# Transposing attention rows and weights by transfers instead of TensorE in a hybrid decoder layer

**Profiler page.** The page is one execution under the profiler, slowest core; times in us unless marked ns, Lnnn a source line. Parts: engine busy times, 40 slices in busy tenths (PEclk is TensorE's granted clock), DMA queues, the critical chain, the costliest instruction groups (busy, mean ns, idle before and its releaser), DMA issues.

```text
span 929.9 us, 13515 instructions; the slowest of 8 cores (921.2 to 929.9 us)
## 1 busy us (share of the span) xinstructions
PE 850.5 (91%) x4640; PEld 424.6 (46%) x4640; DVE 465.6 (50%) x711; ACT 324.9 (35%) x605; POOL 81.3 (9%) x72
## 2 busy tenths in 40 slices
PE   1878999969988899998899999999999999999990
PEld 1334694434447355554444444444444444444440
DVE  2458466778675577776344232323233333334544
ACT  2653135656763434444421211111111111125662
POOL 3036003326010000000000000100000000000000
PEclk9979959979999999999999999999999999999996
DMA  9862622005999200000930000190000900001122
GB/s 174 204 219 31 106 40 53 1 1 85 189 179 164 65 1 1 1 24 1 142 63 1 1 1 1 20 151 1 1 0 1 162 8 1 1 22 69 73 87 113
DMA packets 28465, 57.15 MB, mean 61 GB/s; under 512 B 1360, under 2 KB 13648, under 8 KB 28144
## 3 DMA queue, kind: packets, MB, share of 16 engines
q0 software_dynamic: 22032, 34.11, 23.8%
q1 hardware_dynamic: 6368, 22.17, 7.1%
HBM read 82.01 MB, written 8.39 MB: 97 GB/s over the span
## 4 chain that ended last, share of the span: by engine, by line
PE 79%; DVE 6%; DMA 5%; ACT 5%; issue 4%; POOL 1%; DVEq 0%; SPq 0%; ACTq 0%; POOLq 0%
PE psB L442 37%; PE psA L442 34%; DMA sb_w_glu<-w_in 3%; PE psB L451 2%; DMA sb_h<-x 2%; ACT sb_junk L791 1%; DVE sb_h L1310 1%; PE psA L655 1%; PE psB L553 1%; PE psA L553 1%; PE psB L554 1%; PE psA L554 1%; PE psB L655 1%; DVE sb_t L1299 1%; DVE sb_hs L1095 1%
## 5 line engine op out<-in xcount | busy, mean ns | idle before, releaser
L1310 DVE TENSOR_TENSOR sb_h<-psB,sb_h 128x512 f32<-128x512 f32 x111 | 75.6, 689 | 57.9 <-PE psB L442 57.8
L791 ACT ACTIVATE sb_junk<-sb_h 128x1024 bf16<-128x1024 f32 x64 | 67.6, 1056 | 74.4 <-DVE sb_h L1310 60.0
L442 PE MATMUL psA<-sb_hnT,sb_wg 128*128 128x512 bf16 x352 | 83.8, 381 | 3.4 <-ACT sb_hnT L1024 3.4
L442 PE MATMUL psA<-sb_wd,sb_hmid 128*128 128x512 bf16 x357 | 85.4, 379 | 1.1 <-DVE sb_hmid L1459 1.1
L1459 DVE TENSOR_TENSOR sb_hmid<-psB,sb_sg 128x512 bf16<-128x512 f32 x44 | 30.4, 691 | 107.6 <-PE psB L442 104.8
L442 PE MATMUL psA<-sb_hnT,sb_wu 128*128 128x512 bf16 x352 | 84.2, 383 | 0.0
L1459 DVE TENSOR_TENSOR sb_hmid<-psA,sb_sg 128x512 bf16<-128x512 f32 x44 | 30.4, 691 | 106.6 <-PE psA L442 105.5
L442 PE MATMUL psB<-sb_hnT,sb_wg 128*128 128x512 bf16 x352 | 83.2, 379 | 0.0
L442 PE MATMUL psB<-sb_hnT,sb_wu 128*128 128x512 bf16 x352 | 83.1, 379 | 0.0
L442 PE MATMUL psB<-sb_wd,sb_hmid 128*128 128x512 bf16 x347 | 82.7, 379 | 0.0
L1048 ACT ACTIVATE sb_sg<-psA 128x512 f32<-128x512 f32 x44 | 26.3, 598 | 158.4 <-PE psA L442 158.4
(11 more groups left out here) (167 smaller groups left out, 1124.1 us busy)
## 6 DMA issues: line engine op xcount, KB each, us to landing
sb_h<-x SPq DMA_DIRECT2D x16, 512.0 KB, 11.7
out<-sb_yb SPq DMA_DIRECT2D x16, 512.0 KB, 2.6
sb_wg<-ffn_w_gate_up POOLq DMA_DIRECT2D x2, 1536.0 KB, 16.1
sb_wu<-ffn_w_gate_up POOLq DMA_DIRECT2D x2, 1536.0 KB, 25.1
sb_wd<-ffn_w_down POOLq DMA_DIRECT2D x2, 1536.0 KB, 31.6
sb_wg<-ffn_w_gate_up POOLq DMA_DIRECT2D x2, 1280.0 KB, 13.0
sb_wu<-ffn_w_gate_up POOLq DMA_DIRECT2D x2, 1280.0 KB, 19.4
sb_wd<-ffn_w_down POOLq DMA_DIRECT2D x2, 1280.0 KB, 24.7
```

The costliest lines, as they stand in the source:

```text
L442: i = pe.matmul(out, lhsT=l, rhs=r, start=(j == 0), stop=(j == m - 1))
L791: i = act.activation(out=junk[:], in_=k.h[:, g, :], func=AF.Square, accum_out=k.stat_t[:, si, g:g + 1])
L1310: i = dve.tensor_tensor(out=k.h[:, g, hf * 512:(hf + 1) * 512], in0=b.f32(), in1=k.h[:, g, hf * 512:(hf + 1) * 512], op=ALU.add)
```

**Starting point.**

| | before |
|---|---|
| median of three runs | 930.78 us (929.52 to 931.88) |
| the profiled execution's time | 930.98 us |
| its span (slowest core) | 929.9 us; cores 921.2 to 929.9 us |
| TensorE matmuls busy | 850.5 us, 91% |
| VectorE busy | 465.6 us, 50% |
| ScalarE busy | 324.9 us, 35% |
| SyncE's and ScalarE's hardware queue (q1) | 6368 packets, 22.17 MB, 7.1% of 16 engines' span |
| chain that ended last | PE 79%, DVE 6%, DMA 5%, ACT 5%, issue 4% |

**Reference program.**

```python
h = x + concat(conv_out, gm_out) @ w_out                     # stage 1
h = h + cross_attention(rmsnorm(h, norm_xa_g), mn, wq, wkv, wo)   # stage 2
h = h + swiglu(rmsnorm(h, norm_ffn_g), w_gate_up, w_down)    # stage 3
return rmsnorm(h, final_norm_g)

def cross_attention(hn, mn, wq, wkv, wo):       # 4 heads of 256
    q = hn @ wq;  k, v = split(mn @ wkv)
    p = softmax(q @ k.T * 256 ** -0.5)          # per head, over 256 memory tokens
    return (p @ v) @ wo

def swiglu(hn, w_gate_up, w_down):              # hidden 2816
    g, u = split(hn @ w_gate_up)
    return (silu(g) * u) @ w_down
```

**Patch.** Transposes of the rows of stages 2 and 3 and of the softmax weights are no longer done by TensorE. SyncE issues one transposing transfer from SBUF to SBUF for each 128x1024 bf16 tile, 256 KB, 48 in all, in a fixed order on its queue. The reader waits for the transfer's semaphore, four of which take turns for rows and two for weights. The copies by VectorE and ScalarE go. `output` gets four PSUM banks in place of two.

```diff
+def rows_landed(eng, k, n):
+    eng.wait_ge(k.tr_hs[n % 4], 16 * (n // 4 + 1))
+
+def weights_landed(eng, k, g):
+    eng.wait_ge(k.tr_P[g % 2], 16 * (g // 2 + 1))
...
-    k.rs, k.ro, k.rt = Ring(k.banks[0:4]), Ring(k.banks[4:6]), Ring(k.banks[6:8])
-    k.rb = Ring(k.banks[4:8])
+    k.rs, k.ro, k.rb = Ring(k.banks[0:4]), Ring(k.banks[4:8]), Ring(k.banks[4:8])
...
     # SyncE
+    def rows_transposed2(g):
+        sp.wait_ge(k.hs.sem, k.hs.count(1, g))
+        if g >= 4:
+            for hf in range(2):
+                b, n = k.rs.find("S", g - 4, hf)
+                sp.wait_ge(b.full, n + 1)
+        sp.dma_start_transpose(out=k.hnT2[g % 4][:], in_=k.hs2[(g + 2) % 4][:]).then_inc(k.tr_hs[g % 4], 16)
+
+    def rows_transposed3(g):
+        sp.wait_ge(k.hs.sem, k.hs.count(2, g))
+        sp.dma_start_transpose(out=k.hnT3[:, :, g * 128:(g + 1) * 128],
+                               in_=k.hs3[(g + 2) % 4][:]).then_inc(k.tr_hs[g % 4], 16)
+
+    def weights_transposed(g):
+        sp.wait_ge(k.pn.sem, k.pn.count(g))
+        if g >= 2:
+            for hf in range(2):
+                b, n = k.ro.find("O", g - 2, hf)
+                sp.wait_ge(b.full, n + 1)
+        sp.dma_start_transpose(out=k.PT[g % 2][:],
+                               in_=k.P[g % 2][:].rearrange("p h m -> p (h m)")).then_inc(k.tr_P[g % 2], 16)
+
+    for g in range(4):
+        rows_transposed2(g)
     for hf in range(2):
         b, n = k.rb.find("B", 7, hf)
         sp.wait_ge(b.full, n + 1)
     sp.dma_start(out=k.gb3[:], in_=k.g_ffn_d.partition_broadcast(128)).then_inc(k.ld_gb3, 16)
-    sp.wait_ge(k.hs.sem, k.hs.count(1, NSUB - 1))
-    sp.dma_start(out=k.gbf[:], in_=k.g_fin_d.partition_broadcast(128)).then_inc(k.ld_gbf, 16)
+    weights_transposed(0)
+    for g in range(NSUB):
+        if g + 1 < NSUB:
+            weights_transposed(g + 1)
+        if g + 4 < NSUB:
+            rows_transposed2(g + 4)
+        else:
+            rows_transposed3(g + 4 - NSUB)
+        if g + 5 == NSUB:
+            sp.dma_start(out=k.gbf[:], in_=k.g_fin_d.partition_broadcast(128)).then_inc(k.ld_gbf, 16)
+    for g in range(4, NSUB):
+        rows_transposed3(g)
...
     # TensorE
     def scores(g):
-        made(k.rt, "A2", g)
+        rows_landed(pe, k, g)
...
     def output(g):
-        made(k.rt, "PT", g)
+        weights_landed(pe, k, g)
...
     for g in range(NSUB):
-        weights_transposed(g)
-        if g + 3 < NSUB:
-            A2(g + 3)
         if g + 2 < NSUB:
             scores(g + 2)
         output(g)
-        if g >= NSUB - 4:
-            A3(k.rt, g - (NSUB - 4))
...
     for g in range(4):
-        made(k.rt, "A3", g)
+        rows_landed(pe, k, 16 + g)
     for c in range(6):
         gate_up(0, c)
-        if c < 4:
-            A3(k.r2, 4 + c)
...
                         for g in range(4):
-                            made(k.r2, "A3", 4 * (i + 1) + g)
+                            rows_landed(pe, k, 16 + 4 * (i + 1) + g)
                     gate_up(i + 1, c)
-                if gi == 0 and t + 2 < NT2 and c < 4:
-                    A3(k.r2, 4 * (t + 2) + c)
...
     # ScalarE, exponentials(g): the buffer of weights is free again
-                full(k.rt, "PT", g - 2)
+                weights_landed(act, k, g - 2)
...
     # VectorE, scaled2(g) and scaled3(g): the buffer of scaled rows is free again
-            full(k.rt, "A2", g - 4)
+            rows_landed(dve, k, g - 4)
...
+        rows_landed(dve, k, 16 + g - 4)
```

More of the change, by code:

```diff
@@ L142, in declare @@
     k.st_out = [nc.alloc_semaphore("st_out%d" % i) for i in range(2)]
+    k.tr_hs = [nc.alloc_semaphore("tr_hs%d" % i) for i in range(4)]
+    k.tr_P = [nc.alloc_semaphore("tr_P%d" % i) for i in range(2)]
     def flag(name):
@@ L673, in pe_program @@
             i.then_inc(b.full, 1)
-    def A2(g):
-        pe.wait_ge(k.hs.sem, k.hs.count(1, g))
-        transposes(k.rt, ("A2", g), rows(k.hs2[(g + 2) % 4]))
     def scores(g):
-        made(k.rt, "A2", g)
+        rows_landed(pe, k, g)
         for hf in range(2):
@@ L683, in scores @@
             group(b, n, b.f32(), [(k.hnT2[g % 4][:, q, :], k.A_t[:, q, hf * 512:(hf + 1) * 512]) for q in range(8)])
-    def weights_transposed(g):
-        pe.wait_ge(k.pn.sem, k.pn.count(g))
-        transposes(k.rt, ("PT", g), [k.P[g % 2][:, j // 2, (j % 2) * 128:(j % 2 + 1) * 128] for j in range(8)])
     def output(g):
-        made(k.rt, "PT", g)
+        weights_landed(pe, k, g)
         for hf in range(2):
@@ L693, in output @@
             group(b, n, b.f32(), [(k.PT[g % 2][:, j, :], k.B_t[:, j, hf * 512:(hf + 1) * 512]) for j in range(8)])
-    def A3(ring, g):
-        pe.wait_ge(k.hs.sem, k.hs.count(2, g))
-        transposes(ring, ("A3", g), rows(k.hs3[(g + 2) % 4]))
     for q in range(8):
@@ L701, in pe_program @@
             made(k.r2, "A", q, hf)
-    for g in range(3):
-        A2(g)
     scores(0)
@@ L1020, in squares_out @@
             finish(2, g - 3, g + 1)
[L1022 to L1026, removed]
     exponentials(0)
@@ L1036, in act_program @@
         squares_out(g)
-        if g >= NSUB - 4:
-            transposed(k.rt, g - (NSUB - 4))
     order = [(i, c) for i in range(len(STEPS)) for c in range(FFN_GROUPS[STEPS[i][0]][1])]
@@ L1058, in act_program @@
         gate(0, c)
-        if c < 4:
-            transposed(k.r2, 4 + c)
     for i, (gi, t) in enumerate(STEPS):
@@ L1066, in act_program @@
                 gate(i + 1, r)
-            if gi == 0 and t + 2 < NT2 and r < 4:
-                transposed(k.r2, 4 * (t + 2) + r)
         if gi == 3:
@@ L1380, in dve_program @@
             scaled2(2 + q // 2)
[L1382 to L1390, removed]
     def maxima(g):
@@ L1426, in scaled3 @@
         i.then_inc(k.hs.sem, k.hs.hit(2, g))
-    for g in range(3):
-        transposed2(g)
     maxima(0)
@@ L1437, in dve_program @@
     for g in range(NSUB):
-        weights_transposed(g)
         if g + 1 < NSUB:
             normal(g + 1)
-        if g + 3 < NSUB:
-            transposed2(g + 3)
         if g + 4 < NSUB:
```

**Estimate beforehand.** The prediction took stage 2 to be bound by TensorE: 930.8 us, less 21 us of transposes, plus 2 us net for waits, gives 912 us. The range was 904 to 1000 us, leaning slow for the unpriced transposing transfer.

**After the run.** Run time went down by 1.3%.

| | before | after |
|---|---|---|
| median | 930.78 us (929.52 to 931.88) | 919.34 us (918.1 to 919.6) |
| ratio after to before | | 0.9869, 95% interval 0.9856 to 0.9882 |
| span of the profiled execution | 929.9 us | 918.3 us |
| TensorE matmuls busy | 850.5 us | 826.4 us |
| SyncE's queue (q1): packets, MB | 6368, 22.17 | 57056, 34.76 |

The account below looks back on a forecast made before the run.

Parts of the forecast that it names:

- the exchange of waits: At the stage's start and end, old waits are exchanged for waits on landings, charged at 2 us net.
- Transposes off TensorE: In stages 2 and 3, 48 sets of eight transposes at 0.445 us leave TensorE: 21 us, all on the path.
- The transfer's pace: On one queue, two transfers fit a 6.9 us round at the plain store's pace, no more than 3.45 us each.
- the feared way to the other side: In stage 2, transfers at 5 us each pace 16 rounds of 10 us, adding 50 us: 962 us; slower 0.42.

**Why the prediction was right, and its sum too large a gain.**

The forecast was 912 us and the kernel took 919.34. The direction and the range held, and the gain came from where it was forecast: TensorE no longer does the transposes, and a round of stage 2 fell from 7.80 to 6.90 us. What the sum left out is a collision of the new transfers with a load of weights, which took 14.9 us back. A second miss has the other sign: the exchange of waits, charged at 2 us, gained 4 to 5 us. So the two misses partly cancel, and that 919 lies well inside a range of 904 to 1000 us is partly luck: the range leaned to the slow side for another reason, and without the collision the kernel takes 904.47 us, close to its lower end. Point by point:

**Transposes off TensorE: right.** The forecast took 48 sets of eight transposes at 0.445 us each, 21 us, all on the path. A steady round of stage 2 went from 7.80 to 6.90 us. With the 32 sets of stage 2 alone moved to transfers the kernel took 915.98 us, where the kernel before took 931.2 us in runs beside it; with all 48 moved and the weight load out of their way it took 904.47 us, 26.7 us less than before.

**The transfer's pace: right, and the feared way to the other side did not come.** The forecast let the plain store's pace stand for an unseen transposing transfer, and named 5 us a transfer as the way in which the kernel would end slower. One 256 KB transfer lands 3.3 us after its issue, SyncE is held 1.23 us by it, and two a round filled 41% of the DMA engines' time. A plain store of twice the bytes lands in 2.7 us, so the transposing transfer is slower per byte than the store, but not by enough to pace a round of 6.9 us.

**The 2 us charged for waits: the step that failed, twice.** The forecast said that waits at the stage's start and end would be exchanged for waits on landings at 2 us net. Without the collision the exchange is a gain. The old waits of 3.4 us (stage-3 rows), 3.3 us (the first weights), 2.1 us (copied weights) and 0.5 us (copied rows) add up to 9.3 us; in the kernel with the load held back the new ones are 3.7 us for transposed weights and 1.2 us for VectorE, which writes the operand of the output product, 4.4 us less in all. 931.2 - 21.4 - 4.4 is 905.4 us, and that kernel took 904.47. The second failure is that a landing can be much later than in a quiet round, which the next point shows.

**The collision that was not in the sum: the main cause of the smaller gain.** When the last block of stage 2 is done, GpSimd loads the second group of stage-3 weights, 4.5 MB, and in the same microseconds SyncE transposes the rows of stage 3's second token group. Both use the same 16 DMA engines. Transfers that land in 3.3 us alone took up to 26.3 us, TensorE waited 13.3 us for them and then lost another 1.3 us while the granted clock was 0.81 on the mean. Holding that load back until the rows were through, and nothing else, took the kernel from 919.34 to 904.47 us. Part of the wait came by way of SyncE, which issues these transfers in order: one of them held it for 18.0 us in place of 1.23, and the last one was issued only then. On the old path through TensorE and PSUM no transfer carried those rows, so the load met none that TensorE waited for. The forecast looked at the queue and the latency inside a round, and not at which other transfers were in flight when the stage ends; the page before shows the load's burst in its DMA row, right behind stage 2 (40 slices of 23 us, busy share of the DMA engines in tenths; the burst is in the 20th slice, from 442 us):

```profile
DMA  9862622005999200000930000190000900001122
```

**Why a load on another queue could slow them eightfold.** In the collision the two queues moved the same number of packets, 704 and 700 in 7 us, while the load's packets were some six times as long. So a transfer of 1056 short packets pays for a long one at nearly every step, 159 ns for each pair of packets. The Trainium skill states this turn-taking ("DMA: Bandwidth & Descriptors", section "Queues, rings and completion order": each DMA engine goes round its queues packet by packet), and the trace agrees, with 704 to 700; the counts are sums over 16 engines, so the turns on each engine are inferred. With the load's pieces a quarter as long, and its bytes and place unchanged, the kernel took 905.2 us, the wait fell to 1.6 us, and the counts were equal again, 1424 to 1423 in 5 us, at 56 ns a pair. Two things stay open: why no packet of the transposing queue moved in the first 5 us after the first of these transfers was issued (454 packets to 62 from 427 to 435 us), and by what a transfer holds SyncE.

**What to carry to other kernels.**

Work moved from an engine to transfers moves into competition with every load in flight at that time: look up what the DMA row of the profile shows at each place where the new transfers are needed, above all where a stage ends and the next weights are fetched. Here transfers of 250-byte packets lost most beside a load of packets six times as long; hold such a load back if it is needed late (here from 427 to 489 us at no cost), or cut its pieces shorter. Off the collision, two 256 KB transposing transfers a round hid behind TensorE in a round of 6.9 us.

**What the runs showed of the hardware that was not expected.**

- Two queues at work gave equal packet counts at both lengths tried: 704 to 700 and 687 to 688 beside long packets, 1424 to 1423 beside short ones. Bytes were shared 1.06 to 0.18 MB and 0.54 to 0.35 MB. This does not hold for the first microseconds of the collision, with 454 to 62.
- A transposing transfer is not as quick per byte as plain ones: in stage 2, undisturbed, 5.25 MB filled 41.1% of 70 us of the engines, 182 GB/s while busy, and the quickest stretch, right after the load had ended with transfers queued up (461.5 to 463 us), moved 0.41 MB, 272 GB/s. The plain stores at the kernel's end moved some 400 GB/s while under way (slices of 912 to 918 us). The Trainium skill ("Advanced Engine Details and Errata", section "X-Bar Transpose (TRN2)") expects 350 to 400 GB/s; here the measurement decides, and it is below that in both stretches, in tiles of 128x1024 bf16.
- Congestion reaches the issuing engine: one transposing instruction held SyncE for 18.0 us beside the load, at most 5.2 us beside the same load in shorter pieces, and 1.23 us without it, so that all that stands behind it in SyncE's program waits too.
